# Two-layer hybrid decoder step on Trainium2: squares of eleven more norms summed on GpSimd, two input tiles loaded ahead

## The chip, the cores and the metric

One Trainium2 chip, 8 cores. Every core runs the same program on its own prompt sequence (2048 tokens) and its own 16 of the 128 sample sequences (4 tokens each); all cores read the same weights. The time is that of the slowest core in device microseconds, the median of the runs.

## What is computed

```python
h = x
for i in range(2):                       # D_MODEL 1024, D_FF 3072
    xn = rmsnorm(h, norm_mix[i])
    if i == 0:                           # RG-LRU mixer
        gate, xb = split(xn @ lru_w_in)
        xc = causal_dwconv(xb, width 4)
        r, i_ = sigmoid(block_diag(xc, w_a)), sigmoid(block_diag(xc, w_x))
        a = exp(-8 * r * softplus(-lam))
        hs = scan(h_t = a_t * h_(t-1) + sqrt(1 - a_t**2) * (i_t * xc_t))
        h = h + (gelu(gate) * hs) @ lru_w_out
    else:                                # gMLP mixer, chunks of 128
        u, v = split(gelu(xn @ gm_w_in));  v = layernorm(v)
        h = h + (u * (tril(w_s) @ v + b_s)) @ gm_w_out
    g, u = split(rmsnorm(h, norm_ffn[i]) @ ffn_w_up)
    h = h + (gelu(causal_dwconv(g, width 3)) * u) @ ffn_w_down
    h = h + sigmoid(rmsnorm(h, norm_ple[i]) @ ple_w_gate) * (p[i] @ ple_w_proj)
out = rmsnorm(h, norm_final)             # rmsnorm: x * rsqrt(mean(x*x) + eps) * g
```

Beside `out` the kernel returns the carried states: last recurrent state, last convolution rows, last rows of the ffn gate, and the normalised v rows of the sample group.

## The kernel before

`h` stays in SBUF in float32, features on partitions: 8 blocks (c = 0 to 7) of 128 features by 2112 tokens. Tokens are cut into six tiles of 352 (the last holds 288 prompt and 64 sample tokens). TensorE multiplies in bfloat16. Weights come from HBM as float32 and are cast on the way by DMAs that GpSimd issues; x comes by plain DMAs from SyncE, with two parts of tile 0 and the small vectors from ScalarE's queue.

**The order.** The kernel has one list of named steps, and each of the five engine programs walks the whole list and emits its own part of every step (`do = {...}` at the end of each). `main()` (line 881) yields the frame: `setup`, `ident`, the recurrent mixer (`lru()`, line 677), `ffn(0)`, the first embedding stage, gMLP, `ffn(1)`, the second embedding stage. `placed()` (line 900) holds the steps that are put in by number: all norms, parts of the last recurrent tile, the second embedding stage. `order()` (line 930) merges them: ahead of step n of `main()` it yields every placed part whose number is below n + 1, in the order of their numbers. A number is thus a place in the list and not a time; when steps of `main()` are removed, every number behind them shifts. Each engine runs its part strictly in this order, and a semaphore wait holds everything behind it on that engine.

**Norms.** A norm of a tile is nine or more steps: `sq` for each block (the square), `nsum` (TensorE sums over the partitions with a matrix of ones, scaled by 1/1024, into PSUM), `nstat` (ScalarE: logarithm and exponential, which make the inverse root), and `napp` for each block (VectorE: h times gain times root, into bfloat16). In `NORM_AT` (line 585) each norm has its numbers: four for the pairs of squares, one for the sum, one for the root, four for the pairs of results. The kinds are nm0 and nm1 (mixers), nf0 and nf1 (ffn), np0 and np1 (embeddings), nfin (output). There are two forms. In the plain form the eight squares are written in bfloat16 over the place of the results, by the engines that `self.eng` names, and `nsum` is eight matmuls that add them up in PSUM. In the other form (`scratch`, line 531) ScalarE makes all eight squares in float32 in four buffers (one for the running sum and three in turn), GpSimd adds them up one after another (`sqadd`, line 1808), and `nsum` is one matmul. A square from the fifth on waits until the add that used its buffer is done.

**The start.** `setup` of each engine: SyncE issues parts 0 and 2 of tile 0, waits, and issues tiles 1, 2 and the others (line 1975); ScalarE issues vectors, parts 1 and 3 of tile 0 and the identity (line 1206); GpSimd issues the four quarters of the x projection's weights (`lwx_in`), waits for the first half of tile 1 and issues `lru_w_a`, `lru_w_x` and the gate weights (line 1708); VectorE writes the constants: the ones matrix, epsilon, zeros and small scalings (line 1370). After it come `ident`, `diag` (diagonal matrices by which TensorE does the width-4 convolution) and the recurrent loop: `xb` (projection), `conv`, `ri` (the two gates), `tanh`, `scan`, `gate`, `gmul`, `out` (output projection) and `hout` (add to h). The squares of nm0 1 and 2 are all VectorE's; those of nm0 0 alternate between ScalarE and VectorE. `h_ready` (line 541) gives what a square waits for: for nm0 the landing of the part of x that holds its block, which is a half tile for tile 1.

**Weights of gMLP.** `gw_in` (line 1792) issues three loads of 4 MB at the end of `ffn(0)`, ahead of the embedding stage, on GpSimd.

## Time and profile before

| | us |
|---|---|
| median of 3 runs | 1690.55 (1690.26 to 1832.04) |
| profiled execution, time of the run | 1697.05 |
| its span, slowest core (3) | 1695.5 |
| spans of cores 0 to 3 | 1695.1, 1692.8, 1692.6, 1695.5, granted clock 0.988 to 0.989 |
| spans of cores 4 to 7 | 1682.9, 1688.5, 1681.7, 1687.8, granted clock 0.994 to 0.997 |

The span is from the first to the last instruction of one core; the time of the run has some 1.6 us around it. Rows of the trace are those of core 3. "PE" is TensorE's matmuls, "DVE" VectorE, "ACT" ScalarE, "POOL" GpSimd, "SP" SyncE. Matmuls are pipelined: a row of one matmul shows it from its start to its modelled end, longer than the distance to the next. L1085 is the plain sum of squares, L1081 the single one.

### The profile page before, as it was taken

How to read it: one execution, taken by the hardware profiler on the slowest of the kernel's cores; microseconds unless marked ns; L12 is line 12 of the kernel's file. 1: busy time of each engine (PE TensorE's matmuls, PEld its weight loads, DVE VectorE, ACT ScalarE, POOL GpSimd, SP SyncE). 2: the span in 40 equal slices, each digit the busy share in tenths (PEclk: the TensorE clock that was granted, in tenths of full speed). 3: DMA queues.
4: the chain of work that ended last, by engine and by line, in shares of the span. 5: the costliest groups of instructions: out<-in, count | busy, mean ns of one | idle time of the engine just before them, and what ended most of it. 6: DMA issues, size and time to landing. Idle time of an engine off the chain costs nothing.

```text
span 1695.5 us, 36013 instructions; the slowest of 8 cores (1681.7 to 1695.5 us)
## 1 busy us (share of the span) xinstructions
PE 1649.3 (97%) x10916; PEld 1059.1 (62%) x10916; DVE 1164.3 (69%) x2426; ACT 927.3 (55%) x1895; POOL 484.5 (29%) x993
## 2 busy tenths in 40 slices
PE   5999999999999999999999999999999999999996
PEld 3566665666666666666665556666666666666665
DVE  4866688767656666677567767767755565677776
ACT  3988877554443444556544444656533444555655
POOL 1154345300101010233654343223210011244462
PEclk9999999999999999999999999999999999999998
DMA  8810040320532053003804000500560006001112
GB/s 166 174 53 2 2 81 1 62 51 2 93 58 36 1 98 65 1 2 61 155 20 76 1 1 8 85 1 8 87 119 11 2 13 119 21 5 40 40 50 103
DMA packets 30108, 83.52 MB, mean 49 GB/s; under 512 B 8032, under 2 KB 21664, under 8 KB 24160
## 3 DMA queue, kind: packets, MB, share of 16 engines
q0 software_dynamic: 9712, 59.16, 20.8%
q1 hardware_dynamic: 19232, 20.84, 3.9%
q8 instruction: 94, 1.54, 0.4%
q10 hardware_dynamic: 976, 1.21, 0.3%
q14 instruction: 94, 0.77, 0.2%
HBM read 130.33 MB, written 10.03 MB: 83 GB/s over the span
## 4 chain that ended last, share of the span: by engine, by line
PE 86%; DVE 3%; DMA 3%; issue 3%; ACT 3%; POOL 1%; DVEq 0%; ACTq 0%; POOLq 0%; SPq 0%
PE PS L1120 20%; PE PS L1107 19%; PE PS L1096 18%; PE PS L1130 7%; PE PS L1161 3%; PE PS L1195 3%; PE PS L1170 3%; PE PS L1058 3%; PE PS L1071 2%; PE PS L1014 2%; PE PS L1144 2%; PE PS L1049 2%; DVE SB L1404 1%; DVE SB L1552 1%; DMA SB<-xT 1%
## 5 line engine op out<-in xcount | busy, mean ns | idle before, releaser
L1552 DVE SCALAR_TENSOR_TENSOR SB<-SB 128x352 f32<-128x352 f32 (+1 forms) x560 | 342.3, 611 | 73.8 <-ACT SB L1304 47.3
L1120 PE MATMUL PS<-SB 128*128 128x352 bf16 x2304 | 388.7, 313 | 2.0 <-DVE SB L1585 1.0
L1107 PE MATMUL PS<-SB 128*128 128x352 bf16 x2304 | 388.8, 313 | 1.4 <-DMA SB<-ffn_w_up 1.2
L1096 PE MATMUL PS<-SB 128*128 128x352 bf16 x2304 | 382.3, 314 | 2.2 <-ACT SB L1304 2.1
L1096 PEld LDWEIGHTS PS<-SB 128*128 128x128 bf16 x2304 | 225.4, 98 | 122.3 <-issue 4.1
L1120 PEld LDWEIGHTS PS<-SB 128*128 128x128 bf16 x2304 | 225.6, 98 | 122.0 <-issue 3.3
L1107 PEld LDWEIGHTS PS<-SB 128*128 128x128 bf16 x2304 | 225.6, 98 | 120.4 <-issue 2.0
L1585 DVE TENSOR_TENSOR SB<-SB,PS 128x352 f32<-128x352 f32 x328 | 167.9, 517 | 181.1 <-PE PS L1120 180.3
L1317 ACT ACTIVATE SB<-SB 128x352 f32<-128x352 f32 x288 | 142.8, 496 | 261.1 <-DVE SB L1552 214.9
L1298 ACT ACTIVATE SB<-PS 128x352 f32<-128x352 f32 (+1 forms) x288 | 130.3, 452 | 229.2 <-PE PS L1096 227.6
L1913 POOL COPY SB<-SB 128x2 f32<-128x2 f32 x240 | 45.4, 189 | 648.2 <-DVE SB L1552 648.2
L1577 DVE TENSOR_TENSOR SB<-SB,PS 128x352 bf16<-128x352 f32 x288 | 148.7, 516 | 70.8 <-ACT SB L1317 66.1
L1404 DVE SCALAR_TENSOR_TENSOR SB<-SB,PS 128x352 bf16<-128x352 f32 (+6 forms) x344 | 173.3, 565 | 31.9 <-ACT PS L1236 31.9
L1304 ACT ACTIVATE SB<-PS,SB 128x352 f32<-128x352 f32 x288 | 185.0, 642 | 0.0
L1813 POOL TENSOR_TENSOR SB<-SB 128x352 f32<-128x352 f32 (+6 forms) x140 | 134.2, 959 | 64.4 <-ACT SB L1227 46.1
L1130 PE MATMUL PS<-SB 128*128 128x352 bf16 (+2 forms) x832 | 138.5, 312 | 2.9 <-ACT SB L1331 2.7
L1227 ACT ACTIVATE SB<-SB 128x352 f32<-128x352 f32 (+6 forms) x276 | 116.7, 481 | 34.8 <-POOL SB L1813 30.0
L1130 PEld LDWEIGHTS PS<-SB 128*128 128x128 bf16 x832 | 81.6, 101 | 43.7 <-issue 4.5
L1921 POOL TENSOR_TENSOR SB<-SB 128x352 f32<-128x352 f32 (+1 forms) x80 | 74.9, 946 | 84.2 <-DVE SB L1598 84.2
L1598 DVE SCALAR_TENSOR_TENSOR SB<-SB,PS 128x352 f32<-128x352 f32 (+2 forms) x104 | 50.2, 489 | 49.2 <-ACT SB L1331 48.8
L1331 ACT ACTIVATE SB<-PS 128x352 f32<-128x352 f32 (+2 forms) x104 | 44.7, 440 | 64.4 <-PE PS L1130 52.0
L1014 PE MATMUL PS<-SB 128*128 128x352 bf16 x384 | 68.2, 325 | 2.4 <-DVE SB L1404 2.1
(139 smaller groups left out, 1784.0 us busy)
## 6 DMA issues: line engine op xcount, KB each, us to landing
SB<-ffn_w_up POOLq DMA_DIRECT2D x24, 1024.0 KB, 11.7
SB<-ffn_w_down POOLq DMA_DIRECT2D x12, 1024.0 KB, 12.8
SB<-xT SPq DMA_DIRECT2D x10, 704.0 KB, 11.0
yT<-SB SPq DMA_DIRECT2D x10, 704.0 KB, 3.4
SB<-ple_w_gate POOLq DMA_DIRECT2D x2, 2048.0 KB, 16.4
SB<-gm_w_in POOLq DMA_DIRECT2D x2, 2048.0 KB, 24.2
SB<-lru_w_x_in POOLq DMA_DIRECT2D x4, 512.0 KB, 12.4
SB<-lru_w_g_in POOLq DMA_DIRECT2D x2, 1024.0 KB, 19.2
```

The lines of the kernel that those rows point to most:

```text
L1096: m = pe.eng.matmul(ps, lhsT=wg[slot_of(j)].v(k, (cl * 128, cl * 128 + 128)), rhs=XN[ti].v(k, (0, n)), start=k == 0, stop=k == KC - 1)
L1107: m = pe.eng.matmul(ps, lhsT=wu[slot_of(j)].v(k, (cl * 128, cl * 128 + 128)), rhs=XN[ti].v(k, (0, n)), start=k == 0, stop=k == KC - 1)
L1120: m = pe.eng.matmul(ps, lhsT=wd[slot_of(j)].v(k, (m_ * 128, m_ * 128 + 128)), rhs=z_of(l, p).v(k, (0, n)), start=p == parts[0] and k == 0, ...
L1130: m = pe.eng.matmul(ps, lhsT=(pgate1 if l else pgate0).v(k, (m_ * 128, m_ * 128 + 128)), rhs=XN[t].v(k, (x0, x0 + n)), start=k == 0, stop= ...
L1298: ac.eng.activation(out=gb.v((2, 2 + npr)), in_=ps[:, 0:npr], func=AF.Copy).then_inc(*gcp_done.up(l, i, cl, "p"))
L1304: ac.eng.activation(out=a_of(l, i, cl).v((0, n)), in_=ps, func=AF.Identity, bias=vcol("fcb%d" % l, cg), scale=vcol("fcw%d" % l, 48 + cg)). ...
L1317: ac.eng.activation(out=A, in_=A, func=AF.Gelu_apprx_tanh).then_inc(*gel_done.up(l, i, cl))
L1404: ve.eng.scalar_tensor_tensor(out=N.out[c], in0=hv(c, N.c0, N.n), scalar=vcol(N.gain, c), in1=ps_of(N.n, "norm", nid), op0=ALU.mult, op1=A ...
L1552: m = ve.eng.scalar_tensor_tensor(out=A.v((0, npr)), in0=gb.v((j, j + npr)), scalar=vcol(fw, j * 24 + cg), in1=A.v((0, npr)), op0=ALU.mult ...
L1577: ve.eng.tensor_tensor(out=z_of(l, i).v(cl, (0, n)), in0=a_of(l, i, cl).v((0, n)), in1=ps_of(n, "U", l, i, cl), op=ALU.mult).then_inc(*z_d ...
L1585: ve.eng.tensor_tensor(out=h, in0=h, in1=ps_of(n, "D", l, i, m), op=ALU.add).then_inc(*hD_done.up(l, i, m))
L1813: po.eng.tensor_tensor(out=N.total if c == KC - 1 else N.sum, in0=N.sum, in1=N.sq[c], op=ALU.add).then_inc(*sqadd_done.up(nid, c))
```

## The change

- nm0 of tiles 3 to 5, nf0 of tiles 2 to 5 and nfin of tiles 0 to 3 take the scratch form.
- SyncE issues tile 1 behind the last part of tile 0 (before: behind the first quarter of the x weights), and tile 2 behind `lru_w_x` (before: behind the first half of the gate weights).
- `out` and `hout` of all recurrent tiles are placed by the table `OUT_AT`; before, those of tiles 0 to 4 were in `main()`.
- All tables of numbers are new, since `main()` has fewer steps and the places were chosen anew. The first pair of squares of nm0 1 stands at 0, those of nm0 0 at 1.
- The gMLP weights are loaded in twelve quarters, one ahead of every fourth block of the first embedding stage; their users wait for all four quarters of a matrix.
- `e2m` on VectorE waits for the gate product and the carry of the tile before.

The diff, with the other numbers left out:

```diff
@@ -508,8 +508,11 @@
                 elif kind == "nfin":
                     self.c0, self.n = FTILES[ti]
                     x0 = self.c0 - TN * min(ti, 5)
-                    self.sq = [XN[min(ti, 5)].v(c, (x0, x0 + self.n)) for c in range(KC)]
-                    self.eng = ["act"] * 8 if ti > 3 else ["act", "pool"] * 4
+                    if ti < 4:
+                        self.scratch(XN[ti].off, 4)
+                    else:
+                        self.sq = [XN[min(ti, 5)].v(c, (x0, x0 + self.n)) for c in range(KC)]
+                        self.eng = ["act"] * 8
                     if ti < 5:
                         self.out = [hv(c, self.c0, self.n) for c in range(KC)]
                     else:
@@ -519,7 +522,7 @@
                     self.c0, self.n = PTILES[ti]
                     x = lxn[ti % 3] if kind == "nm0" else XN[ti]
                     self.out = [x.v(c, (0, self.n)) for c in range(KC)]
-                    if kind == "np0" and ti < 5 or kind == "nf1" and ti > 1 or kind == "np1" and ti < 5:
+                    if kind == "np0" and ti < 5 or kind == "nf1" and ti > 1 or kind == "np1" and ti < 5 or kind == "nf0" and ti > 1 or kind == "nm0" and ti > 2:
                         self.scratch(x.off, 4)
                     else:
                         self.sq = self.out
@@ -583,66 +586,74 @@
...
-            ("nm0", 0): ((4, 4, 4, 4), 4, 4, (4, 4, 4, 4)),
-            ("nm0", 1): ((42, 54, 54, 58), 58, 58, (58, 58, 58, 58)),
-            ("nm0", 2): ((162, 162, 166, 173), 181, 216, (216, 216, 216, 216)),
-            ("nm0", 3): ((389, 389, 389, 389), 391, 391, (391, 391, 391, 414)),
-            ("nm0", 4): ((419, 422, 422, 422), 464, 566, (566, 566, 566, 566)),
-            ("nm0", 5): ((598, 598, 598, 610), 637, 742, (742, 749, 761, 761)),
...
-            ("nf0", 2): ((1030, 1030, 1030, 1030), 1041, 1059, (1066, 1066, 1067, 1067)),
-            ("nf0", 3): ((992, 992, 992, 992), 992.02, 992.02, (1001, 1019, 1023, 1023)),
-            ("nf0", 4): ((1067, 1076, 1076, 1076), 1084, 1116, (1116, 1116, 1118, 1118)),
-            ("nf0", 5): ((1162, 1198, 1198, 1200), 1208, 1235, (1298, 1298, 1334, 1348)),
...
+            ("nm0", 0): ((1, 1, 1, 1), 1, 1, (1, 1, 1, 1)),
+            ("nm0", 1): ((0, 31, 39, 39), 47, 47, (51, 51, 51, 51)),
+            ("nm0", 2): ((157, 162, 173, 178), 178, 216, (216, 216, 216, 216)),
+            ("nm0", 3): ((313, 353, 366, 371), 376, 376, (376, 376, 376, 376)),
+            ("nm0", 4): ((400, 402, 477, 514), 514, 539, (539, 539, 539, 542)),
+            ("nm0", 5): ((566, 566, 578, 587), 656, 695, (695, 695, 695, 701)),
...
+            ("nf0", 2): ((950, 950, 956, 956.1), 979, 979, (979, 987, 987, 987)),
+            ("nf0", 3): ((912, 912, 912.01, 912.02), 916, 922, (926.02, 926.03, 926.03, 943)),
+            ("nf0", 4): ((906.1, 987, 989, 994), 1013, 1038, (1040, 1046, 1061, 1066)),
+            ("nf0", 5): ((1081, 1108, 1145, 1145), 1161, 1192, (1211, 1211, 1254, 1279)),
...
+        OUT_AT = [
+            [309, 331, 331, 331, 331, 351, 355, 436],
+            [469, 469, 496, 496, 496, 525, 593, 593],
+            [621, 651, 651, 656, 664, 680, 680, 733],
+            [733, 795, 813, 816, 816, 821, 828, 889],
+            [891, 891, 891, 891.1, 901, 906, 906, 906],
+            [1020, 1020, 1020, 1020, 1020, 1020.1, 1020.1, 1023],
+        ]
...
@@ -686,8 +697,6 @@
                     yield ("e2c", ti - 1, 7)
                 yield ("conv", ti, 6)
                 yield ("xc", ti, 6)
-                if ti > 1:
-                    yield ("out", ti - 2, 0)
                 yield ("conv", ti, 7)
                 yield ("xc", ti, 7)
                 yield ("ri", ti, 0)
@@ -701,10 +710,6 @@
                         if c:
                             yield ("carry", ti - 1, c - 1)
                         yield ("scan", ti - 1, c)
-                    if ti > 1:
-                        if c:
-                            yield ("out", ti - 2, c)
-                        yield ("hout", ti - 2, c)
                     if c:
                         yield ("ri", ti, c)
                 if ti > 0:
@@ -732,8 +737,6 @@
                 yield ("e2m", 5, c)
                 if c:
                     yield ("e2c", 5, c - 1)
-                yield ("out", 4, c)
-                yield ("hout", 4, c)
             yield ("e2c", 5, 7)
             for c in range(KC):
                 yield ("gate", 5, c)
@@ -884,9 +887,11 @@
                 yield s
             for s in ffn(0):
                 yield s
-            yield ("gw_in",)
+            yield ("gw_ln",)
             for ti in range(6):
                 for m in range(KC):
+                    if m % 4 == 0:
+                        yield ("gw", 2 * ti + m // 4)
                     for s in ple(0, ti, m):
                         yield s
             for s in gmlp():
@@ -918,8 +923,9 @@
             for c in range(KC):
                 yield SCAN5_AT[c], [("h0", 5, c), ("scan", 5, c)]
                 yield GMUL5_AT[c], [("carry", 5, c), ("gmul", 5, c)] + ([("oh",)] if c == 7 else [])
-            for c in range(KC):
-                yield OUT5_AT[c], [("out", 5, c), ("hout", 5, c)] + ([("lw", 1, "gu")] if c == 7 else [])
+            for ti in range(6):
+                for c in range(KC):
+                    yield OUT_AT[ti][c], [("out", ti, c), ("hout", ti, c)] + ([("lw", 1, "gu")] if (ti, c) == (5, 7) else [])
             for c in range(KC):
                 yield MASK_AT[c], [("wmask", c)]
             for c in range(KC):
...
@@ -1450,6 +1456,9 @@
                 n = width(ti)
                 a = av[c].v((0, n))
                 ve.wait_ge(exp_done, ti, c)
+                if ti:
+                    ve.wait_ge(gmul_dve, ti - 1, c)
+                    ve.wait_ge(carry_done, ti - 1, c)
                 ve.eng.tensor_tensor(out=a2m[c].v((0, n)), in0=a, in1=a, op=ALU.mult).then_inc(*e2_dve.up(ti, c, "m"))
 
             def e2c(ti, c):
@@ -1789,12 +1798,14 @@
                 load(bd_in, (), bd.all, bdraw.rearrange("p (g t) -> p g t", g=8))
                 load(m64_in, (), m64b.all, m64)
 
-            def gw_in():
-                po.wait_ge(D_done, 0, 35, KC - 1)
-                po.wait_ge(ofc_out, 0)
-                load(gwv_in, (), gw_v.all, kp(w_gin[1], KC))
-                load(gwu_in, (), gw_u.all, kp(w_gin[0], KC))
-                load(gwo_in, (), gw_o.all, kp(w_gout, KC))
+            def gw(j):
+
+                if j == 0:
+                    po.wait_ge(D_done, 0, 35, KC - 1)
+                    po.wait_ge(ofc_out, 0)
+                landed, w, src = ((gwv_in, gw_v, w_gin[1]), (gwu_in, gw_u, w_gin[0]), (gwo_in, gw_o, w_gout))[j // 4]
+                q = j % 4
+                load(landed, (q,), w.v((2 * q, 2 * q + 2)), kp(src, KC)[:, 2 * q:2 * q + 2])
 
             def sq(nid, c):
                 N = NORMS[nid]
...
@@ -1974,9 +1985,9 @@
 
             def setup():
                 load_x(0, 4, (0, 2))
-                sp.wait_ge(lwx_in[0])
+                sp.wait_ge(x_in[0, 3])
                 load_x(1, 2)
-                sp.wait_ge(lwg_in[0])
+                sp.wait_ge(lwi_in)
                 load_x(2, 2)
                 sp.wait_ge(lwo_in)
                 load_x(3, 2)
```

## Rows read from the trace of the kernel before

**Rows 1.** The page, part 1: busy us, share of the span, instructions.
```profile
PE 1649.3 (97%) x10916; PEld 1059.1 (62%) x10916; DVE 1164.3 (69%) x2426; ACT 927.3 (55%) x1895; POOL 484.5 (29%) x993
```

**Rows 2.** Windows view: busy us (instructions) by engine, granted clock, DMA share, GB/s.
```profile
500.00:700.00 200.00, 200.00 (x1353) 131.53 (x1351) 122.79 (x265) 84.84 (x179) 26.92 (x97) 1.00 0.25 43
```

**Rows 3.** Timeline of TensorE: start, us, line, shapes, count, idle before and its releaser.
```profile
18.26 7.34 PE L1014 MATMUL PS<-SB 128*128 128x352 bf16 x24 [2.05 <-DVE SB L1404]
...
33.20 1.36 PE L1014 MATMUL PS<-SB 128*128 128x352 bf16 x8
...
36.19 2.64 PE L1085 MATMUL PS<-SB 128*128 128x352 bf16 x8
...
39.76 1.95 PE L1049 MATMUL PS<-SB 128*128 128x352 bf16 x12 [0.55 <-DMA SB<-lru_w_x]
...
60.45 0.76 PE L1033 MATMUL PS<-SB 128*128 128x352 bf16 x4 [0.42 <-ACT SB L1247]
```

**Rows 4.** Windows view: the recurrent stage, and the stretch into the first ffn.
```profile
100.00:200.00 100.00, 97.51 (x648) 62.62 (x647) 71.61 (x148) 84.32 (x164) 40.80 (x80) 1.00 0.01 2
250.00:310.00 60.00, 56.49 (x358) 34.92 (x356) 53.11 (x118) 46.88 (x97) 31.73 (x47) 0.97 0.00 1
```

**Rows 5.** Groups by line: count, busy us, mean ns, idle before, releasers.
```profile
L1813 POOL TENSOR_TENSOR SB<-SB 128x352 f32<-128x352 f32 (+6 forms) x140 | 134.2, 959 | 64.4 <-ACT SB L1227 46.1 <-POOL SB L1813 17.7 <-ACT SB L1298 0.2
L1227 ACT ACTIVATE SB<-SB 128x352 f32<-128x352 f32 (+6 forms) x276 | 116.7, 481 | 34.8 <-POOL SB L1813 30.0 <-DVE SB L1585 1.6 <-DMA SB<-xT 1.3
...
L1806 POOL TENSOR_TENSOR SB<-SB 128x352 bf16<-128x352 f32 x40 | 35.6, 916 | 48.9 <-PE PS L1058 48.9
...
L1706 POOL DMA_DIRECT2D SB<-gm_w_in x2 | 1.1, 552 | 0.0
```

**Rows 6.** Timeline of VectorE and GpSimd in the first ffn slices.
```profile
276.07 0.59 DVE L1552 SCALAR_TENSOR_TENSOR SB<-SB 128x352 f32<-128x352 f32 x1
...
278.99 0.85 POOL L1876 TENSOR_TENSOR SB<-SB 128x352 bf16<-128x352 bf16 x1
279.13 1.09 DVE L1552 SCALAR_TENSOR_TENSOR SB<-SB 128x352 f32<-128x352 f32 x1
```

**Rows 7.** Windows view of L1552 alone: VectorE's busy us (instructions), clock, DMA share.
```profile
250.00:310.00 60.00, 7.76 (x10) 0.97 0.00 1
```

**Rows 8.** Timeline of ScalarE: the last square of tile 0.
```profile
11.50 0.50 ACT L1227 ACTIVATE SB<-SB 128x352 bf16<-128x352 f32 x1 [0.81 <-DMA SB<-xT]
```

**Rows 9.** Chain that ended last, up to 47 us: start, us, what.
```profile
1.05 6.24 DMA SB<-xT
...
16.20 11.34 DMA SB<-xT
```

**Rows 10.** DMA queues from 15 to 28 us: packets, MB, share of 16 engines.
```profile
q0 software_dynamic: 412, 1.47, 67.8%
q1 hardware_dynamic: 977, 1.34, 30.3%
```

**Rows 11.** Timeline of VectorE at the start.
```profile
1.16 0.17 DVE L1371 MEMSET SB<- 128x128 bf16 x1 [1.16 <-PEq L186]
...
1.31 0.09 DVE L1375 MEMSET SB<- 128x32 bf16 x1
7.17 0.17 DVE L1377 TENSOR_SCALAR SB<-SB 128x8 f32<-128x8 f32 x1 [5.77 <-DMA SB<-vecs]
...
9.04 0.17 DVE L1380 TENSOR_SCALAR SB<-SB 128x8 f32<-128x8 f32 x1 [1.63 <-ACT SB L1215]
11.69 0.23 DVE L1384 CAST SB<-SB 128x128 bf16<-128x128 f32 x1 [2.48 <-DMA SB<-cst]
12.03 1.39 DVE L1389 TENSOR_SCALAR SB<-SB 128x128 bf16<-128x128 bf16 x8
13.33 1.82 DVE L1399 TENSOR_TENSOR SB<-SB 128x352 bf16<-128x352 f32 x4
17.53 4.02 DVE L1404 SCALAR_TENSOR_TENSOR SB<-SB,PS 128x352 bf16<-128x352 f32 x8 [2.38 <-ACT PS L1236]
```

More of the change, by code:

```diff
@@ L1155, in V @@
                 nt = NS if smp else 128
-                pe.wait_ge(gwv_in)
+                pe.wait_ge(gwv_in, 3)
                 for hh in range(2):
@@ L1167, in u @@
                 ps = bank("L", ("u", ti, g), n, (ugel_done, (ti, g)))
-                pe.wait_ge(gwu_in)
+                pe.wait_ge(gwu_in, 3)
                 for k in range(KC):
@@ L1188, in W @@
                 ps = bank("L", ("W", ti, m_), n, (hW_done, (ti, m_)))
-                pe.wait_ge(gwo_in)
+                pe.wait_ge(gwo_in, 3)
                 for k in range(KC):
@@ L1954, in ggm @@
                                      op=ALU.mult).then_inc(*ggm_pool.up(ti, g))
-            do = {"setup": setup, "lwo": lwo, "lw": lw, "P0": P0, "Pb": load_Pb, "prep_in": prep_in, "gw_in": gw_in, "sq": sq, "sqadd": sqadd, "halo": halo,
+            do = {"setup": setup, "lwo": lwo, "lw": lw, "P0": P0, "Pb": load_Pb, "prep_in": prep_in, "gw": gw, "sq": sq, "sqadd": sqadd, "halo": halo,
                   "halo_out": halo_out, "e2m": e2m, "e2c": e2c, "mul": mul, "gmul": gmul, "gact": gact, "ghalo": ghalo, "hple": hple, "vrs": vrs, "vt": vt_,
@@ L2013, in ofc, with gw_ln @@
                 sp.eng.dma_start(out=o_fc[l].rearrange("p (c s k) -> p c s k", c=24, k=2), in_=OFC.all).then_inc(*ofc_out.land(l))
-            def gw_in():
+            def gw_ln():
                 sp.wait_ge(D_done, 0, 35, KC - 1)
@@ L2036, in ystore @@
                     sp.eng.dma_start(out=yv[:, 4 * i:4 * i + 4], in_=blk).then_inc(*y_out.land(ti, i))
-            do = {"setup": setup, "olc": olc, "oh": oh, "fcs": fcs_, "prep_in": prep_in, "ofc": ofc, "gw_in": gw_in, "vt": vt_, "ystore": ystore}
+            do = {"setup": setup, "olc": olc, "oh": oh, "fcs": fcs_, "prep_in": prep_in, "ofc": ofc, "gw_ln": gw_ln, "vt": vt_, "ystore": ystore}
             for s in order():
```

27 lines of the change are left out of this document (13 added, 14 removed), and 62 rows, old and new, of tables (NORM_AT, PLE1_AT).

## The prediction

> **What bounds the kernel now.** I read the page's busy shares first, then the wait table, then timelines of the start and of the stretch 250 to 310 us. TensorE is busy 97% of the span, and no other engine is above 69% [rows 1]. In an undisturbed stretch it issues 1353 matmuls in 200 us, 0.148 us each [rows 2]; this pace, not the overlapping mean of a matmul row, is what one matmul less is worth. So the end is set by the number of matmuls plus the places where TensorE has none to issue. Two such places bear on this change. The first is the start: the first projection matmul comes at 18.26 us [rows 3]. The second is the stretch 250 to 310 us: 358 matmuls in 60 us, where 0.148 us each would be 53 us, so some 7 us are lost there, and VectorE is busy 53.1 of the 60 [rows 4].
>
> **Part 1: eleven norms with summed squares.** Each of nm0 3 to 5, nf0 2 to 5 and nfin 0 to 3 had eight ones-matmuls for its sum of squares, and has one afterwards: 11 x 7 = 77 matmuls of 352 columns less. At 0.148 us that is 11.4 us. Fourteen of them (nf0 2 and 3) lie in the stretch that VectorE paces, where a matmul less only lengthens a later wait; I count them at nothing and the other 63 at 63 x 0.148 = 9.3 us. In exchange ScalarE gets 32 more squares (4 for each of nm0 3 to 5, nf0 2 and nfin 0 to 3), and GpSimd loses 32 squares of 0.916 us and gets 77 adds of 0.959 us, 73.8 - 29.3 = 44.5 us more [rows 5]. What hides this: GpSimd is busy 29% of the span and would be at 31% (529 of 1695.5 us) [rows 1], and the sum of a norm is needed only some steps later. If the cover is gone, one norm costs its chain of seven adds, 6.7 us, less what was there before.
>
> A place where the cover is thin is nf0 3: its squares stand about gate step 3 of tile 5 and its sum two gates later, so TensorE may come some 2 to 3 us before the adds are through. It lies in the stretch where TensorE has 7 us to spare, so I take it at nothing; bounds 0 and 3 us.
>
> GpSimd's adds also meet VectorE. A filter tap of 352 columns (L1552) took 0.59 us alone, and 1.09 us when it began while a GpSimd multiply ran [rows 6]. At most 21 of the new adds (nf0 2 to 4) fall among such taps: 21 x 0.5 = 10.5 us of VectorE if every one met a tap, and nothing if none; most will not, as only 10 taps of this kind fall in 250 to 310 us [rows 7], so I take 0 and keep up to 5 us for the range. The Trainium skill, SBUF — State Buffer, section "Who interferes with whom", speaks against the change here: a VectorE instruction with two SBUF inputs and a GpSimd instruction that reads SBUF exclude each other for the whole instruction. The pair of taps agrees with that rule.
>
> **Part 2: the start.** This is the part that I think decides. SyncE now issues tile 1 when the last part of tile 0 has landed, and not when the first quarter of the x weights has. That part releases ScalarE's last square at 11.50 us [rows 8]; in the run before tile 1 was issued at 16.20 us [rows 9]. So the load starts 4.7 us sooner. But the new table puts the first two squares of nm0 1 at position 0, and `order()` emits whatever is below n + 1 ahead of step n: they stand ahead of `setup`, as the very first instructions of VectorE, and wait for the first half of tile 1. Behind them in VectorE's queue stand its memsets, the four squares of tile 0, the eight results of nm0 0, the identity and the diagonals, and TensorE waits for all of these. The load that came off nobody's path is now ahead of everything.
>
> When does that half land? In the run before it took 11.34 us, and landed at 27.54 us [rows 9], with the DMA engines in use by the four weight quarters throughout. From 15 to 28 us queue 0 (the weights) used 67.8% of 16 engines over 13 us for 412 packets, 0.34 us each, and queue 1 (x) 30.3% for 977, 0.065 us each [rows 10]. If the queues take turns, a packet of x costs 0.41 us, and the 32 that each engine has of a 704 KB half (1408 bytes each, 16 engines) take 13 us: 11.5 + 13 = 24.5 us, plus the slowest engine; I take 26 us. It can't be much later than 27.5 us, since by then the same engines had moved both the weights and this half. The lower bound is the shortest load of the trace, 6.24 us [rows 9]: 17.7 us. The Trainium skill, DMA: Bandwidth & Descriptors, section "Issuing engines are not separate DMA queues", says that DMAs of all issuers run on the same 16 engines and interleave; the shares of both queues in one window agree.
>
> From there VectorE does: two squares, half of the 1.82 us that four take, 0.9 us; setup, 0.24 us of memsets and three small operations of 0.17 us, together 0.75 us; four squares, 1.82 us [rows 11]. That ends at 26 + 3.5 = 29.5 us. In the run before the four squares ended at 13.33 + 1.82 = 15.15 us, and the first projection came 3.1 us behind them [rows 3, 11]. The same distance puts it at 32.6 us: 14.4 us late. The identity and the first two diagonals (0.23 + 1.39 us) now follow the results, but the first convolution needs them only after three projections (7.34 us), so they cost nothing.
>
> What comes back: the sum of nm0 1 is early now, and its 8 matmuls, which took 2.64 us, can take the 1.36 us of the eight projections before them (1.3 us less); the wait of 0.55 us for `lru_w_x` and the 0.42 us before the last convolution of tile 1, about when GpSimd's queue holds for tile 2, go too [rows 3]. 2.3 us in all. ScalarE's pace in the gate steps stays. Net +12.1 us; bounds 12.1 - 8.3 = 3.8 (landing at 17.7 us) and 15.9 (landing at 27.5 us and nothing back).
>
> **Part 3: the rest.** Twelve quarter loads of the gMLP weights in place of three are 9 more issues of 0.55 us on GpSimd [rows 5], which waits on nobody's behalf there; the last quarter is issued before the last PLE tile is done, and the first quarter at the place of before: nothing. Outputs of the recurrent block are placed by table, with the same matmuls: nothing. The two new waits of the square on VectorE are on VectorE's own earlier work: nothing. The moved steps of all other norms stay within some 10 us of their old places: nothing, with 6 us either way, since the waits that they could remove or make are the 7 us that TensorE loses in 250 to 310 us [rows 4].
>
> **The sum**, made against the profiled execution: span 1695.5 - 9.3 + 12.1 = 1698.3 us, 2.8 us more. That execution took 1697.05 us, 6.5 us over the median of 1690.55 us, because its granted clock dipped a little more; the difference carries over: 1690.55 + 2.8 = 1693.4 us.
>
> **The rivals.** (a) The half of tile 1 lands soon, near 17.7 to 20 us, since the ring of SyncE is served ahead of the weights: the start costs 3.8 to 6 us, and the time is about 1686. For it: nothing holds the issue itself. Against it: 11.34 us for the same half, issued into the same traffic [rows 9]. (b) The start costs nothing, as VectorE's order turns out not to matter: 1690.55 - 11.4 - 2.3 = 1676.9. Against it: TensorE's first projection directly follows VectorE's results [rows 3, 11]. (c) Slower than before by more: ScalarE becomes the bound of the recurrent stage. It is busy 84.3 of 100 us there [rows 4], and each of nm0 3 to 5 gives it four more squares of some 0.48 us and makes its squares 4 to 7 wait for GpSimd's adds, 30.0 us over the 20 norms that do so now, 1.5 us a norm [rows 5]: 3 x 3.4 = 10 us, were none of it covered. It decides from the point where ScalarE's idle 15.7 us per 100 are used up at the gate steps; then 1693.4 + 10 = 1703. Against it: the squares are spread over 20 to 60 steps. (d) The queue effect is as forecast and the moved steps clear most of the 7 us of 250 to 310 us: 1687.
>
> **How the numbers follow.** Forecast 0.5, (a) 0.15, (b) 0.07, (c) 0.18, (d) 0.10. The likeliest case gives 1693.4 us. Its own bounds are 1685 and 1701; with (a), (d) and most of (c) the range is 1681 to 1704. A measurement of this kernel tells some 2% (34 us) from no change. Faster than 1657 would need three times the matmuls' gain; slower than 1724 two rivals at full price. So within 2% 0.94, faster 0.02, slower 0.04.
>
> **What would show it.** In the changed profile: VectorE's first instruction a square (L1399's successor) near 26 us, its memsets behind it, the first projection near 32 us; ones-matmuls 184 - 88 = 96 in groups of eight and 31 single; GpSimd's adds 217; ScalarE's squares 308; TensorE's pace from 500 us unchanged. I am wrong if VectorE's memsets still stand at 1.2 us, if the half lands before 20 us, or if TensorE gains new waits on the adds of nm0 3 to 5.

## The result, and the profile after

| | us | ratio to before, 95% interval |
|---|---|---|
| before, median of 4 runs beside it | 1690.44 | |
| changed kernel, median of 4 runs | 1716.8 | 1.0152 [1.0134, 1.0170] |

The changed kernel is 26.4 us slower by the medians and 25.7 by the ratio: 1.5%, clearly more than nothing, and far from the 1693.4 us forecast; 1716.8 lies above the range of 1681 to 1704 too. Some executions fall into a second, slower state (1993.02 us is one of these four): the medians here count them, and the ratios leave them out. Its slowest core in the profiled execution is core 2 with a span of 1716.3 us. The page, part 1, answers to [rows 1]:

```profile
PE 1637.1 (95%) x10833; PEld 1047.6 (61%) x10839; DVE 1183.1 (69%) x2426; ACT 944.5 (55%) x1930; POOL 541.2 (32%) x1047
```

TensorE has 77 matmuls less by its weight loads (the row of matmuls shows 83, as some records are missing) and 12 us less work, and the span is 21 us longer: idle time went from 46 to 79 us. The profiled execution of the kernel before took 6.6 us more than its median and this one 1.3 us more than its own, so the two profiles differ by less than the medians do. The groups by line (count, busy us, mean ns, idle before and its releasers) hold what was counted ahead: 217 adds, 308 squares, 96 ones-matmuls in eights, 31 single ones. They answer to [rows 5]:

```profile
L1824 POOL TENSOR_TENSOR SB<-SB 128x352 f32<-128x352 f32 (+5 forms) x217 | 219.6, 1012 | 118.4 <-ACT SB L1233 89.2 <-POOL SB L1824 27.5 <-ACT SB L1304 0.7
...
L1233 ACT ACTIVATE SB<-SB 128x352 f32<-128x352 f32 (+6 forms) x308 | 132.4, 482 | 47.5 <-POOL SB L1824 35.5 <-DVE SB L1594 9.3 <-PE PS L1136 1.6
...
L1091 PE MATMUL PS<-SB 128*128 128x352 bf16 (+2 forms) x96 | 20.7, 326 | 34.6 <-DVE SB L1384 28.6 <-DVE SB L1410 1.9 <-DVE SB L1405 1.9
...
L1087 PE MATMUL PS<-SB 128*128 128x352 bf16 (+3 forms) x31 | 10.0, 323 | 4.7 <-POOL SB L1824 4.7
```

An add is now 1012 ns on average where it was 959 [rows 5]; if the 140 old ones are as they were, a new one takes 1.11 us, an estimate from the two rows. (Line numbers of the engines' programs are 6 to 11 higher than before.) The waits of TensorE name three places: who waited for whom, us in total, times, longest:

```profile
PE PS L1091 <- DVE SB L1384: 28.6, 1, 28.6
...
PE PS L1087 <- POOL SB L1824: 4.7, 3, 4.1
...
PE PS L1039 <- POOL SB L1838: 3.9, 3, 1.6
```

**The start** is as the prediction drew it. VectorE's timeline, beside [rows 11]:

```profile
27.20 0.96 DVE L1405 TENSOR_TENSOR SB<-SB 128x352 bf16<-128x352 f32 x2 [27.20 <-DMA SB<-xT]
28.13 0.17 DVE L1377 MEMSET SB<- 128x128 bf16 x1
...
28.47 1.83 DVE L1405 TENSOR_TENSOR SB<-SB 128x352 bf16<-128x352 f32 x4
32.68 1.56 DVE L1410 SCALAR_TENSOR_TENSOR SB<-SB,PS 128x352 bf16<-128x352 f32 x3 [2.38 <-ACT PS L1242]
```

Its first instruction is the pair of squares of tile 1, and the constants stand behind it. TensorE's first projection, and the load of the half tile from the chain that ended last:

```profile
33.41 7.45 PE L1020 MATMUL PS<-SB 128*128 128x352 bf16 x24 [2.05 <-DVE SB L1410]
```

```profile
11.29 15.81 DMA SB<-xT
```

The projection comes 15.1 us after that of [rows 3]. At tile 1 and at the gates that follow, 13.4 us of it are left. The load starts 4.9 us sooner than in [rows 9], and lands only 0.4 us sooner.

**Tiles 3 to 5** are where the prediction had no cost. `L1039 <- POOL L1838` is the width-4 convolution waiting for three columns that GpSimd copies in; the kernel before has no such wait in the profiled execution. GpSimd's timeline in tile 4 (the adds of nm0 5 are L1824, the copies L1851 and L1838, the square of the recurrence L1862):

```profile
180.51 4.20 POOL L1824 TENSOR_TENSOR SB<-SB 128x352 f32<-128x352 f32 x1 [18.87 <-ACT SB L1233]
...
186.05 0.93 POOL L1824 TENSOR_TENSOR SB<-SB 128x352 f32<-128x352 f32 x1 [0.20 <-POOL SB L1824]
186.91 0.19 POOL L1851 COPY SB<-SB 128x3 bf16<-128x3 bf16 x1
...
189.10 0.94 POOL L1824 TENSOR_TENSOR SB<-SB 128x352 f32<-128x352 f32 x1
...
191.11 0.19 POOL L1851 COPY SB<-SB 128x3 bf16<-128x3 bf16 x1
191.23 0.19 POOL L1838 COPY SB<-SB 128x3 bf16<-128x3 bf16 x1
```

and TensorE's, in the same stretch:

```profile
191.57 0.76 PE L1039 MATMUL PS<-SB 128*128 128x352 bf16 x4 [1.20 <-POOL SB L1838]
...
195.13 0.76 PE L1039 MATMUL PS<-SB 128*128 128x352 bf16 x4 [1.61 <-POOL SB L1838]
...
200.60 0.76 PE L1039 MATMUL PS<-SB 128*128 128x352 bf16 x4 [1.12 <-POOL SB L1838]
```

The reader should see a queue: seven adds stand ahead of and between copies of 0.19 us, and each convolution starts just after its copy (0.15 to 0.25 us). The lag behind the kernel before (its core 3, as in the rows) goes from 13.4 us at the gates of tile 1 to 15.8 at those of tile 2 and 21.3 at the first `ri` of tile 4. The lag mixes the adds with the output projections, which the tables moved from tile to tile; a comparison below separates them.

**The sum of nf0 3** is the third place. TensorE's timeline, and the windows view of the matmuls behind the wait (busy us and count by engine, granted clock, DMA share, GB/s):

```profile
277.14 6.13 PE L1064 MATMUL PS<-SB 128*128 128x352 bf16 x40
287.34 0.45 PE L1087 MATMUL PS<-SB 128*128 128x352 bf16 x1 [4.07 <-POOL SB L1824]
287.58 5.99 PE L1064 MATMUL PS<-SB 128*128 128x352 bf16 x24
```

```profile
288.00:292.00 4.00, 4.00 (x16) 1.95 (x15) 3.74 (x8) 3.87 (x5) 4.00 (x5) 0.50 0.02 4
```

TensorE stands for 4.07 us and then runs at a granted clock of 0.50, which is 1.2 GHz of its two levels: 24 gate matmuls take 5.99 us. The lag is 20.5 us at the gates of tile 5 and 25.9 at the first projection of the ffn; the spans differ by 20.8 us. From 500 to 700 us TensorE issues 1353 matmuls as before [rows 2].

### The profile page after: what moved, and what is told of

Read it like the earlier page. It is cut to its first block, busy times and chain, and to the rows that moved or that the text cites. A ratio compares the mean times of both kernels' runs of the same rounds, so it can differ in the third digit from the quotient of the medians.

```text
span 1716.3 us, 36001 instructions; the slowest of 8 cores (1708.5 to 1716.3 us)
## 1 busy us (share of the span) xinstructions
PE 1637.1 (95%) x10833; PEld 1047.6 (61%) x10839; DVE 1183.1 (69%) x2426; ACT 944.5 (55%) x1930; POOL 541.2 (32%) x1047
## 4 chain that ended last, share of the span: by engine, by line
PE 81%; DVE 5%; issue 5%; ACT 3%; POOL 3%; DMA 2%; DVEq 0%; ACTq 0%; POOLq 0%; SPq 0%
PE PS L1126 19%; PE PS L1113 17%; PE PS L1102 17%; PE PS L1136 6%; PE PS L1167 3%; PE PS L1201 3%; PE PS L1176 3%; PE PS L1064 3%; PE PS L1020 2%; POOL SB L1824 2%; PE PS L1077 2%; DMA SB<-xT 1%; DVE SB L1561 1%; PE PS L1150 1%; PE PS L1039 1%
## 5 line engine op out<-in xcount | busy, mean ns | idle before, releaser
L1561 DVE SCALAR_TENSOR_TENSOR SB<-SB 128x352 f32<-128x352 f32 (+1 forms) x560 | 347.1, 620 | 75.8 <-ACT SB L1310 46.9
L1594 DVE TENSOR_TENSOR SB<-SB,PS 128x352 f32<-128x352 f32 x328 | 168.4, 518 | 171.7 <-PE PS L1126 170.2
L1824 POOL TENSOR_TENSOR SB<-SB 128x352 f32<-128x352 f32 (+5 forms) x217 | 219.6, 1012 | 118.4 <-ACT SB L1233 89.2
L1233 ACT ACTIVATE SB<-SB 128x352 f32<-128x352 f32 (+6 forms) x308 | 132.4, 482 | 47.5 <-POOL SB L1824 35.5
L1136 PE MATMUL PS<-SB 128*128 128x352 bf16 (+2 forms) x832 | 132.4, 302 | 3.4 <-ACT SB L1337 3.3
## 6 DMA issues: line engine op xcount, KB each, us to landing
SB<-lru_w_x_in POOLq DMA_DIRECT2D x4, 512.0 KB, 13.2
```

Source lines behind the costliest of these rows:

```text
L1136: m = pe.eng.matmul(ps, lhsT=(pgate1 if l else pgate0).v(k, (m_ * 128, m_ * 128 + 128)), rhs=XN[t].v(k, (x0, x0 + n)), start=k == 0, stop= ...
L1233: ac.eng.activation(out=N.sq[c], in_=hv(c, N.c0, N.n), func=AF.Square).then_inc(*sq_act.up(nid, c))
L1561: m = ve.eng.scalar_tensor_tensor(out=A.v((0, npr)), in0=gb.v((j, j + npr)), scalar=vcol(fw, j * 24 + cg), in1=A.v((0, npr)), op0=ALU.mult ...
L1594: ve.eng.tensor_tensor(out=h, in0=h, in1=ps_of(n, "D", l, i, m), op=ALU.add).then_inc(*hD_done.up(l, i, m))
L1824: po.eng.tensor_tensor(out=N.total if c == KC - 1 else N.sum, in0=N.sum, in1=N.sq[c], op=ALU.add).then_inc(*sqadd_done.up(nid, c))
```

## The experiments

The theory after this reading (A): three separate costs, the pair ahead of `setup`, the adds of nm0 in GpSimd's queue, the late sum of nf0 3. Rivals: the costs overlap; ScalarE's extra squares are the cause; the new tables cost by themselves. All kernels, each against the kernel before on its chip (0.001 in the ratio is 1.7 us; the ratio compares means, and four of the twelve counted runs of the kernel with the squares placed later came to some 1720 us):

| kernel | median us | ratio, 95% interval |
|---|---|---|
| changed, pair moved from 0 to 27 | 1701.84 | 1.0064 [1.0046, 1.0082] |
| changed, nm0 3 to 5 plain | 1706.71 | 1.0096 [1.0077, 1.0114] |
| changed, nf0 2 to 5 plain | 1711.98 | 1.0128 [1.0112, 1.0144] |
| changed, nfin 0 to 3 plain | 1717.66 | 1.0160 [1.0138, 1.0182] |
| the first three together | 1686.75 | 0.9974 [0.9952, 0.9996] |
| pair moved, squares of nm0 4 and 5 placed later | 1702.05 | 1.0089 [1.0049, 1.0129] |
| before, nfin 0 to 3 scratch | 1717.56 | 1.0137 [1.0085, 1.0189] |
| before, with the start of the changed kernel | 1706.94 | 1.0090 [1.0062, 1.0117] |
| three together, nm0 3 to 5 all on ScalarE | 1686.9 | 0.9981 [0.9971, 0.9990] |
| three together, nfin plain too | 1689.89 | 0.9992 [0.9981, 1.0002] |
| three together, nf0 2, 4, 5 scratch | 1686.83 | 0.9982 [0.9973, 0.9991] |
| three together, nf0 2 to 5 scratch, sum of nf0 3 later | 1692.1 | 1.0005 [0.9996, 1.0015] |

### One part undone at a time

```diff
-            ("nm0", 1): ((0, 31, 39, 39), 47, 47, (51, 51, 51, 51)),
+            ("nm0", 1): ((27, 31, 39, 39), 47, 47, (51, 51, 51, 51)),
```

> The changed kernel with one number altered: the first pair of squares of nm0 1 at 27 and not at 0, so that VectorE's setup, constants and the squares of tile 0 no longer stand behind the landing of tile 1. Theory A (the start costs what the trace of the changed kernel shows, first projection 15.1 us late and 13.6 us left at the gates of tile 0): VectorE's memsets near 1.2 us, first projection at 18 to 19 us, 1716.8 - 14 = 1703 us, still 12 us slower than before. Rival B (the later stretches were late for the same reason, and the whole loss goes with it): 1716.8 - 26 = 1691 us or less. Rival C (the late start only fills time that is lost to weights anyway): 1716 us.

15.0 us less, 14.9 by the ratios. TensorE's timeline shows the first projection at once, and 2.2 us ahead of [rows 3]:

```profile
16.02 6.74 PE L1020 MATMUL PS<-SB 128*128 128x352 bf16 x24 [3.13 <-DVE SB L1410]
```

VectorE's timeline shows where the 2.2 us come from:

```profile
14.21 4.02 DVE L1410 SCALAR_TENSOR_TENSOR SB<-SB,PS 128x352 bf16<-128x352 f32 x8 [2.17 <-ACT PS L1242]
18.15 0.22 DVE L1390 CAST SB<-SB 128x128 bf16<-128x128 f32 x1
```

The squares and results of nm0 0 now stand ahead of the identity and the diagonals; in [rows 11] they stand behind them. That is the place of nm0 0 in the new table, 1 in place of 4, and not the earlier loads: ScalarE's last square of tile 0 starts at 11.51 us as it did at 11.50 [rows 8].

The place of one pair in one table is worth more than half of the whole loss.

```diff
-                    if kind == "np0" and ti < 5 or ... or kind == "nf0" and ti > 1 or kind == "nm0" and ti > 2:
+                    if kind == "np0" and ti < 5 or ... or kind == "nf0" and ti > 1:
```

> The changed kernel with the plain form for nm0 3 to 5: eight ones-matmuls each, squares by ScalarE and GpSimd in turn, every number of the tables kept. Theory A (seven adds per norm stand in GpSimd's queue ahead of the halo copies and the squares of a that convolution and scan wait for, above all in the projections of tile 4, where the changed kernel lost 5 to 6 us): 21 matmuls cost 3.1 us and the loss of tiles 3 to 5 goes: 1716.8 + 3.1 - 7 = 1713 us, with no wait of the convolution on GpSimd's halo copy. Rival B (the loss there comes from the output projections placed by table, whatever the form of the norms): 1716.8 + 3.1 = 1720 us and the wait stays.

10.1 us less (9.5 by the ratios) with 21 matmuls more, which at 0.148 us [rows 2] are 3.1 us: the adds cost 13.2 us. The direction was expected, the size was not. The gate matmuls of a tile show where it arises: those of tiles 0 and 3 in the changed kernel (core 2), then in this one (core 0).

```profile
83.51 9.71 PE L1064 MATMUL PS<-SB 128*128 128x352 bf16 x64
...
213.77 9.71 PE L1064 MATMUL PS<-SB 128*128 128x352 bf16 x64
```

```profile
83.43 9.71 PE L1064 MATMUL PS<-SB 128*128 128x352 bf16 x64
...
203.06 9.71 PE L1064 MATMUL PS<-SB 128*128 128x352 bf16 x64
```

The distance is 0.1 us at the gates of tile 0, 3.0 at tile 1, 6.9 at tile 2 and 10.7 at tile 3, and 10.7 still at tile 5. So the whole cost arises between the gates of tiles 0 and 3, and the waits for the copies, 3.9 us, are all in the last of these three stretches. In the one before it TensorE waits 2.5 us for ScalarE's tanh, 1.1 for its copies and 0.5 for VectorE, where this kernel waits 0.2 in all. How much of that is a slower VectorE beside the adds and how much a late square on ScalarE was not separated.

```diff
-                    if kind == "np0" and ti < 5 or ... or kind == "nf0" and ti > 1 or kind == "nm0" and ti > 2:
+                    if kind == "np0" and ti < 5 or ... or kind == "nm0" and ti > 2:
```

> The changed kernel with the plain form for nf0 2 to 5, tables kept. Theory A (21 adds between the last gates and the first ffn slices delay the sum of nf0 3 by 4.1 us and GpSimd's part of the filter, and so the down projections, which there lost some 5 us more than before): 28 matmuls cost up to 4.2 us, of which those of nf0 2 and 3 lie in waits, and 6 to 8 us come back: 1713 us. Rival B (VectorE paces that stretch whatever GpSimd does): 1716.8 + 2 = 1719 us.

4.8 us less (4.1 by the ratios). TensorE's timeline of this kernel, at the sum that stood for 4.07 us:

```profile
282.12 1.36 PE L1091 MATMUL PS<-SB 128*128 128x352 bf16 x8
283.32 3.74 PE L1064 MATMUL PS<-SB 128*128 128x352 bf16 x24
```

Seven matmuls more (eight of 1.36 us for one of 0.45), no wait, and the same 24 gate matmuls in 3.74 us where they took 5.99: the wait cost its 4.07 us and 2.25 us of clock behind it.

```diff
-                    if ti < 4:
-                        self.scratch(XN[ti].off, 4)
-                    else:
-                        self.sq = ...; self.eng = ["act"] * 8
+                    self.sq = ...; self.eng = ["act"] * 8 if ti > 3 else ["act", "pool"] * 4
```

> The changed kernel with the plain form for nfin 0 to 3, tables kept: 28 matmuls more, 28 x 0.148 = 4.1 us. Theory A (in the last stage the adds are covered by TensorE's work, and this part of the change is the one that pays): 1716.8 + 4.1 = 1721 us. Rival B (here too GpSimd's chain holds something up): 1717 us or less.

0.9 us more (1.4 by the ratios), nearer to rival B, but 4.1 us is inside the intervals; a later run does this better.

### The three together

> The changed kernel with its first pair of squares of nm0 1 at 27 and with nm0 3 to 5 and nf0 2 to 5 in the plain form; what stays of the change is the scratch form of nfin 0 to 3, SyncE's earlier loads, the gMLP weights in quarters, the output projections by table and the new places. Theory A (the loss is three separate costs: the wait at the start, the adds of nm0, the adds of nf0): the three parts undone one at a time gave 15.0, 10.1 and 4.8 us, so together 29.9: 1716.8 - 29.9 = 1687, 3.8 us under the kernel before. Theory B (the costs overlap: part of each is the same slack of TensorE used up once): less than the sum comes back, 1692 or more. Theory C (the output projections by table or the new places cost something of their own, hidden so far): also 1692 or more, and TensorE then shows its loss against the kernel before between 150 and 300 us.

1686.75 us, where the sum of the three gives 1686.9; by the ratios the sum gives 0.9984, inside this kernel's interval. Within some 4 us, its width either way, the costs are separate, and no cost of the new tables is seen under them. This version beats both kernels: 4.4 us under before by the ratio on the same chip (3.4 by the medians), 30 under the changed one.

### The start alone, on the kernel before

```diff
-                sp.wait_ge(lwx_in[0])
+                sp.wait_ge(x_in[0, 3])
                 load_x(1, 2)
-                sp.wait_ge(lwg_in[0])
+                sp.wait_ge(lwi_in)
...
-            ("nm0", 1): ((42, 54, 54, 58), ...
+            ("nm0", 1): ((0, 54, 54, 58), ...
```

> The kernel before with the start of the changed one alone: SyncE issues tiles 1 and 2 at the changed kernel's waits, and the first pair of squares of nm0 1 stands at 0, ahead of VectorE's setup. Theory A (the place of the pair makes the whole of the start's loss): VectorE's first instruction near 27 us, the first projection near 33 us, and 13 to 15 us more: 1704 to 1706. Theory B (the loss at the start is only paid because later parts of the change have used up the slack): under 8 us more, 1698 or less.

16.8 us more by the medians, 15.2 by the ratio: theory A, and a little more than it gave. Nothing else of the change is in this kernel. VectorE's timeline, then TensorE's:

```profile
27.36 0.96 DVE L1399 TENSOR_TENSOR SB<-SB 128x352 bf16<-128x352 f32 x2 [27.36 <-DMA SB<-xT]
```

```profile
35.25 1.93 PE L1014 MATMUL PS<-SB 128*128 128x352 bf16 x4 [2.05 <-DVE SB L1404]
```

The first projection is 1.8 us later than in the changed kernel: here nm0 0 has its old place, and the identity and the diagonals stand ahead of its squares.

### ScalarE's share of the loss in nm0

```diff
-                        ... else ["dve"] * 8 if ti < 3 else ["act", "pool"] * 4,
+                        ... else ["dve"] * 8 if ti < 3 else ["act"] * 8,
```

> The kernel with the pair at 27 and nm0 3 to 5 and nf0 2 to 5 in the plain form (1686.8 us), with all eight squares of nm0 3 to 5 on ScalarE in place of four, and none on GpSimd: 12 squares of some 0.48 us more for ScalarE, 12 of some 0.92 us fewer for GpSimd, no adds, the same matmuls. This is the load that the scratch form puts on ScalarE, without its adds. Theory A (the loss of the scratch form in nm0 is that of the adds on GpSimd): ScalarE's squares are hidden, 1686 to 1688. Theory B (ScalarE is the bound of the recurrent stage, my rival (c)): up to 5.8 us more, 1690 to 1693; the scratch form of nm0 cost 10.1 us and saved 21 matmuls (3.1 us), so this would be near half of its 13.2 us.

1686.9 us: twelve more squares on ScalarE are free at these places. The half of my rival (c) that prices them falls; the loss is that of the adds and of what waits for them.

### The adds in another place

```diff
-            ("nm0", 4): ((400, 402, 477, 514), 514, 539, ...
-            ("nm0", 5): ((566, 566, 578, 587), 656, 695, ...
+            ("nm0", 4): ((471, 475, 479, 490), 514, 539, ...
+            ("nm0", 5): ((631, 635, 639, 650), 671, 695, ...
```

> The changed kernel with the first pair of nm0 1 at 27 and with the squares (and so the adds) of nm0 4 and nm0 5 put behind the halo copies and carries of the tile before: nm0 4 from 400, 402, 477, 514 to 471, 475, 479, 490; nm0 5 from 566, 566, 578, 587 to 631, 635, 639, 650 and its sum from 656 to 671. All stay in the scratch form, so the count of matmuls, squares and adds is that of the kernel with the pair alone moved (1701.8 us). Theory A (the adds cost through their place in GpSimd's queue: they stand ahead of the halo copies for which TensorE's convolution waits, and the first of them takes 4 to 5 us while VectorE runs its gate products): the adds are harmless behind the copies and about 8 us come back (3.8 in tile 4 and 4.5 in tile 5): 1694, and no convolution of tiles 3 and 4 waits for a halo copy. Theory B (the adds or ScalarE's twelve extra squares cost wherever they stand): 1700 to 1704, with the loss at ri(3) and ri(4) in place of the convolutions.

1702.05 us, no gain over 1701.84: the time is theory B's. The trace of core 2, which spans 1698.3 us as against 1698.1 with the pair alone moved, shows both at work. No convolution waits for a copy any more, and the first `ri` of tile 4 comes at 179.5 us where it came at 184.9: 5.4 us gained. They are lost right behind it. ScalarE's timeline:

```profile
183.84 0.50 ACT L1233 ACTIVATE SB<-SB 128x352 f32<-128x352 f32 x1 [1.15 <-POOL SB L1824]
184.24 1.64 ACT L1292 ACTIVATE SB<-SB 128x352 f32<-128x352 f32 x4
...
186.48 0.50 ACT L1233 ACTIVATE SB<-SB 128x352 f32<-128x352 f32 x1 [0.22 <-POOL SB L1824]
187.00 1.28 ACT L1270 ACT_TABLE_LOAD   x1
```

TensorE's, and VectorE's:

```profile
188.99 2.08 PE L1055 MATMUL PS<-SB 128*128 128x352 bf16 x8 [4.56 <-ACT SB L1270]
```

```profile
193.47 0.52 DVE L1541 TENSOR_TENSOR SB<-SB,PS 128x352 f32<-128x352 f32 x1 [4.06 <-PE PS L1077]
```

The seven adds run from 180.5 to 190.2 us; squares 5 and 7 (of 0 to 7) wait for buffers, the roots (L1292) and the tanh with its table load (L1270) stand behind them on ScalarE, TensorE's `ri` waits 4.56 us for the tanh to free its bank, and VectorE 4.06 us for the output projection behind it. After the wait the granted clock is 0.50 from 190 to 192 us. ScalarE itself stood only 1.4 us for buffers (1.15 and 0.22); for the rest it was at work, as the new places pack the eight squares closely in front of the tanh. So an add chain can hold two queues, GpSimd's by its adds and ScalarE's by its buffers; the buffers' share of this loss is the smaller one.

### What the final norms are worth

> The same kernel (1686.8 us) with nfin 0 to 3 in the plain form too, so that no norm has changed its form: what is left of the change is SyncE's earlier loads, the quarters of the gMLP weights, the output projections by table and the new places. Theory A (28 matmuls are worth 0.148 us each): 4.1 us more, 1690.9. Theory B (undoing them in the changed kernel cost 0.9 us): 1687.7, and the rest of the change is worth 2 to 3 us by itself.

1689.89 us. The ratio is 0.0011 above that of the kernel with all of nm0's squares on ScalarE, which ran on the same chip: 1.9 us for 28 matmuls (2.0 by the medians of the executions that the ratios count). This lies between the theories and nearer to B, and 4.1 is still inside the intervals. What no norm's form explains (earlier loads, tables, quarters) is at most a gain of 1 to 2 us, and its interval [0.9981, 1.0002] reaches nothing.

```diff
-                    self.sq = ...; self.eng = ["act"] * 8 if ti > 3 else ["act", "pool"] * 4
+                    if ti < 4: self.scratch(XN[ti].off, 4)
+                    else: self.sq = ...; self.eng = ["act"] * 8
```

> The kernel before with the scratch form for nfin 0 to 3 alone (28 matmuls less, all places as before). Theory A (a matmul less is worth 0.148 us in the full stretches): 28 x 0.148 = 4.1 us less, 1686.6. Theory B (at the end of the kernel TensorE waits for others anyway, as undoing this part of the change cost 0.9 us only): 0 to 1.5 us less, 1689.2 to 1690.7.

Both theories fail: the same form at the old places is 23 us slower by the ratio (this kernel's runs scatter from 1710 to 1725 us). Core 2's waits of TensorE and two of its rows at the sums:

```profile
PE PS L1084 <- POOL SB L1816: 17.4, 4, 5.2
```

```profile
1568.63 0.45 PE L1084 MATMUL PS<-SB 128*128 128x352 bf16 x1 [2.87 <-POOL SB L1816]
...
1613.16 0.45 PE L1084 MATMUL PS<-SB 128*128 128x352 bf16 x1 [5.24 <-POOL SB L1816]
```

Each sum stands too close behind its squares for seven adds, which take 7.7 us at best (0.93 us each and 0.20 between). In the new tables the longest such wait of nfin is 0.73 us. So the new places are no decoration: they are what makes the form pay here, 1 to 2 us gained or 23 us lost.

### nf0: which tile, and can its sum be placed better

```diff
-                    if kind == "np0" and ti < 5 or kind == "nf1" and ti > 1 or kind == "np1" and ti < 5:
+                    if kind == "np0" and ti < 5 or ... or kind == "nf0" and ti in (2, 4, 5):
```

> The same kernel (1686.8 us) with nf0 2, 4 and 5 in the scratch form and nf0 3 plain: 21 matmuls less. Theory A (the whole loss of nf0's new form is the one wait of 4.1 us for the sum of nf0 3, whose adds are pressed between the last squares and the gate of block 5): the others gain 7 matmuls each, 1683.7, or 1684.7 if those of nf0 2 fall where TensorE waits anyway. Theory B (the adds of nf0 2, 4 and 5 also cost, through the taps that they slow or GpSimd's products behind them): 1687 or more, and TensorE's wait at the down projections for VectorE's products grows.

1686.83 us: nf0 2, 4 and 5 neither cost nor bring, though they are 21 matmuls less. That leaves the 4 to 5 us to nf0 3. For the others it is nearer to theory B: TensorE waits 7.5 us in six stops for VectorE's products (L1594) where it waited 4.6 in four (on the slowest core of each; 5.6 us on core 2 of this kernel).

```diff
-            ("nf0", 3): ((912, 912, 912.01, 912.02), 916, 922, ...
+            ("nf0", 3): ((912, 912, 912.01, 912.02), 921, 922, ...
```

> The kernel with the pair at 27 and nm0 3 to 5 plain (nf0 2 to 5 and nfin 0 to 3 in the scratch form), and the sum of nf0 3 moved from 916 to 921: behind the gates of blocks 5 to 7 of tile 5 and not ahead of them. Theory A (nf0's form costs only because TensorE stands 4.1 us before those gates for the last of seven adds, and runs them at half its clock afterwards): the three gates cover the wait, TensorE doesn't stop there, its granted clock stays at 1.00 in this stretch, and the 4.8 us come back: 1685 to 1687.5, not above the plain form (1686.8). Theory B (the adds are late for what follows as well, so that VectorE's results of nf0 3 and the taps behind them come late wherever the sum stands): 1690 to 1692, and the wait turns up at the first projections or down projections of the ffn.

Theory B again: 1692.1 us, 5.2 us above the three together by the ratios. The wait for the sum is 0.27 us, and the loss has moved behind it. GpSimd's timeline of this kernel, then VectorE's, ScalarE's and TensorE's:

```profile
263.13 1.62 POOL L1824 TENSOR_TENSOR SB<-SB 128x352 bf16<-128x352 f32 x1 [0.20 <-POOL SB L1824]
264.71 4.45 POOL L1878 TENSOR_TENSOR SB<-SB 128x352 f32<-128x352 f32 x4
```

```profile
263.94 3.53 DVE L1478 TENSOR_TENSOR SB<-SB 128x352 f32<-128x352 f32 x3
```

```profile
274.47 0.59 ACT L1318 ACTIVATE SB<-SB 128x352 f32<-128x352 f32 x1 [3.46 <-POOL SB L1898]
```

```profile
271.16 2.30 PE L1102 MATMUL PS<-SB 128*128 128x352 bf16 x8 [2.23 <-ACT SB L1310]
```

With nf0 3 plain (the three together, core 0) the last of GpSimd's products of the recurrence ahead of VectorE's (L1878) is done before VectorE comes to its three, and these take less:

```profile
258.87 0.93 POOL L1878 TENSOR_TENSOR SB<-SB 128x352 f32<-128x352 f32 x1 [0.41 <-ACT SB L1292]
```

```profile
260.81 2.03 DVE L1478 TENSOR_TENSOR SB<-SB 128x352 f32<-128x352 f32 x3
```

The adds end at 264.7 us, the four products of GpSimd start only then and run beside VectorE's, its gate products and the zero columns of the filter (L1898) come later still, ScalarE waits 3.46 us for those, and TensorE 2.23 us for ScalarE; the granted clock is 0.72 from 270 to 276 us. The queue is what is late, not the sum.

## Why the prediction was wrong

**The count and the pace of the matmuls** were right: 77 fewer, and 1353 in the 200 us from 500 us, as before. What they bring was not: the 28 of nfin brought 1 to 2 us, and the 21 of nf0 2, 4 and 5 nothing.

**Part 2, the start,** was right in its mechanism and near in its size. Forecast: the half lands at 26 us, the first projection at 32.6, net +12.1. The trace has 27.20, 33.41, and 13.4 us left at tile 1, so the term was 1.3 us too small; of the 2.3 us that were to come back, 1.7 did, and the wait of 0.42 us before the last convolution of tile 1 stayed. Undone, the pair was worth 15.0 us, as it had also hidden what the new place of nm0 0 brings: the first projection 2.2 us forward, 1.0 us of it left at tile 1. Rivals (a) and (b) fall, and so does (d): with no norm's form changed and the pair moved, the moved steps bring 1.4 us by the ratio, with an interval that reaches nothing, and not most of 7.

**Part 1's sentence "What hides this: GpSimd is busy 29% of the span"** is the step that failed. For nm0 3 to 5 the forecast was -3.1 us (21 matmuls), and the runs gave +10.1. The busy share of the whole span said nothing of the stretches in which GpSimd's queue holds copies that TensorE waits for (3.9 us), nor of what ScalarE and VectorE hand to TensorE late beside the adds; how the rest of the 13.2 us divides between these two stays open. The question what is queued behind a step was put to VectorE at the start and not to GpSimd here. For the same reason the sign of being wrong that the prediction named, new waits of TensorE on the adds of nm0 3 to 5, looks at the wrong instruction: the sums hardly wait, and the steps behind the adds do. The chain of seven was also priced at 6.7 us, without the 0.20 us between two adds, and takes 7.7.

**Part 1's thin cover of nf0 3** was seen (2 to 3 us, taken at nothing because TensorE has slack there). It was 4.07 us, it cost 2.25 us more in clock, and the 7 us that TensorE was taken to have to spare there did not absorb it: nf0 was forecast at -2.1 us (nf0 4 and 5) and came out at +4.8. The later sum shows that even the cover in the order would not have helped.

**Part 3,** which puts the moved steps at nothing, with 6 us either way, holds for the sum of all tables (the ratio 0.9992), but not for its reason: with nfin's form the places decide over some 25 us (23 lost at the old ones, 1 to 2 gained at the new).

The terms by the medians, against the forecast of +2.8: the pair 2.9 more than the start's 12.1, nm0 13.2 more, nf0 6.9 more, nfin (-4.1 forecast, -1 to -2 measured) 2 to 3 more, the rest, with the gain of nm0 0, 1 to 2 less. They sum to 24 us, give or take one, and 26.4 measured less 2.8 is 23.6. Rival (c) named the right direction and place with the wrong cause: the twelve squares cost ScalarE nothing; that its buffers wait for the adds was part of its text, and the moved adds show such waits, 1.4 us of them. Its 1703 us came from 1.5 us a norm, a mean over norms that have room.

## What to carry to other kernels

Before moving work to a little-used engine, write down the short steps that already stand in its queue and who waits for them: its busy share over the span is no cover for a chain of adds of which each takes five times as long as the copy behind it. Then compare the new version with one that has this part alone undone, stretch by stretch, since the waits that the profile names (3.9 us here) can be a small part of what the move costs (13.2). Count the chain's length (here 7.7 us) against the distance between the last input and the consumer, at each of its places and on both engines that it holds. And an instruction that waits for a late load should not stand ahead of a program's set-up work: one pair of squares placed first cost 15 of 1690 us.
